# Latent attention stage: the squares of two heads folded into one tile, six sums of products in place of fifteen

**Profiler page.** The page is one execution under the profiler, slowest core; times in us unless marked ns, Lnnn a source line. Parts: engine busy times, 40 slices in busy tenths (PEclk is TensorE's granted clock), DMA queues, the critical chain, the costliest instruction groups (busy, mean ns, idle before and its releaser), DMA issues.

```text
span 1665.2 us, 24509 instructions
## 1 busy us (share of the span) xinstructions
PE 1649.6 (99%) x8381; PEld 1364.1 (82%) x8381; DVE 917.7 (55%) x1732; ACT 792.6 (48%) x1233; POOL 715.0 (43%) x378
## 2 busy tenths in 40 slices
PE   9999999999999999999999999999999999999999
PEld 6788677888988899888888888888888888888887
DVE  6799877559427387746555531154774555555100
ACT  6333566337454545455445433336765545545222
POOL 4344212444644576344444445444402444444445
PEclk9999999999999999999999999999999999999999
DMA  6233211533423210133323333332201233332333
GB/s 215 87 114 107 77 39 47 170 98 105 129 90 100 77 39 26 51 99 92 101 88 101 101 101 101 108 100 89 64 14 58 95 97 92 101 95 94 102 113 113
DMA packets 44381, 153.56 MB, mean 92 GB/s; under 512 B 4976, under 2 KB 5104, under 8 KB 44272
## 3 DMA queue, kind: packets, MB, share of 16 engines
q1 hardware_dynamic: 41184, 145.10, 28.2%
q10 hardware_dynamic: 3120, 7.43, 1.4%
HBM read 150.15 MB, written 2.10 MB: 91 GB/s over the span
## 4 chain that ended last, share of the span: by engine, by line
PE 90%; DVE 5%; issue 2%; ACT 2%; POOL 1%; DMA 0%; POOLq 0%; SPq 0%; ACTq 0%; DVEq 0%
PE DB L776 9%; PE DB L1221 9%; PE DB L1220 9%; PE DB L1219 9%; PE DB L778 9%; PE DB L777 9%; PE DB L1238 5%; PE DB L1240 5%; PE DB L1239 5%; PE SC L913 3%; PE SC L1101 2%; PE DB L935 2%; PE DB L831 2%; PE DB L799 1%; PE DB L801 1%
## 5 line engine op out<-in xcount | busy, mean ns | idle before, releaser
L665 POOL TENSOR_TENSOR WL<-RAW,WH 128x1024 fp32r<-128x1024 f32 x257 | 620.1, 2413 | 893.3 <-ACT WH L1348 890.6
L1348 ACT ACTIVATE WH<-RAW 128x1024 fp32r<-128x1024 f32 x257 | 272.4, 1060 | 577.6 <-PE DB L1240 174.7
L1219 PE MATMUL DB<-XH,WH 128*128 128x512 f32 x640 | 249.0, 389 | 0.0
L1220 PE MATMUL DB<-XL,WH 128*128 128x512 f32 x640 | 249.0, 389 | 0.0
L1221 PE MATMUL DB<-XH,WL 128*128 128x512 f32 x640 | 249.0, 389 | 0.0
L776 PE MATMUL DB<-XH,WH 128*128 128x512 f32 x568 | 228.7, 403 | 1.7 <-DVE XL L2062 0.8
L778 PE MATMUL DB<-XH,WL 128*128 128x512 f32 x568 | 221.8, 390 | 0.0
L777 PE MATMUL DB<-XL,WH 128*128 128x512 f32 x568 | 221.4, 390 | 0.0
L1220 PEld LDWEIGHTS DB<-XL,WH 128*128 128x128 f32 x640 | 120.1, 188 | 25.1
L1219 PEld LDWEIGHTS DB<-XH,WH 128*128 128x128 f32 x640 | 120.1, 188 | 24.9
L1221 PEld LDWEIGHTS DB<-XH,WL 128*128 128x128 f32 x640 | 120.1, 188 | 24.9
(11 more groups left out here) (530 smaller groups left out, 2998.3 us busy)
## 6 DMA issues: line engine op xcount, KB each, us to landing
RAW<-in_stream_dram SPq DMA_DIRECT2D x267, 512.0 KB, 3.5
TP<-in_toep_dram ACTq DMA_DIRECT2D x4, 512.0 KB, 3.5
X<-in_xt_dram ACTq DMA_DIRECT2D x1, 2048.0 KB, 13.9
out_dram<-X SPq DMA_DIRECT2D x8, 256.0 KB, 4.4
X<-in_xt_dram ACTq DMA_DIRECT2D x4, 256.0 KB, 6.7
X<-in_xt_dram SPq DMA_DIRECT2D x4, 256.0 KB, 6.1
MRAW<-in_memt_dram ACTq DMA_DIRECT2D x2, 512.0 KB, 4.6
CONST<-in_consts_dram SPq DMA_DIRECT2D x1, 448.0 KB, 8.9
```

Source lines behind the costliest of these rows:

```text
L665: nc.gpsimd.tensor_tensor(WL[:, s, :], RAW[:, j, :], WH[:, s, :].bitcast(F32), ALU.subtract).then_inc(lo_done, 1)
L1219: mm(o, WH[:, s, c], xh(k), start=(k == 0), stop=False)
L1220: mm(o, WH[:, s, c], xl(k), start=False, stop=False)
L1348: A(WH[:, n % SPLIT, :], RAW[:, n % RING, :], ACT.Copy).then_inc(hi_done, 1)
```

**Old kernel.**

- three timed runs: 1667.03, 1668.63, 1668.53 us (median 1668.53)
- the profiled execution: 1666.99 us, of which 1665.2 us is the span from first to last instruction
- PE, DVE, ACT, POOL busy: 99%, 55%, 48%, 43% of the span
- mean granted PE clock: 0.998 of full

**Reference program.**

```
q = (rms_norm_2(cq, qa_g) @ w_uq).reshape(B, S, MLA_HEADS, MLA_QK)
kv = (rms_norm_2(ckv, kva_g) @ w_ukv).reshape(B, S, MLA_HEADS, MLA_NOPE + MLA_VDIM)
k = jnp.concatenate([k_nope, k_rope], axis=-1)
q = rms_norm_2(q, qn_g)      # y = x * rsqrt(mean(x*x) + eps), over 192 values
k = rms_norm_2(k, kn_g)
```

**Change tried.** The squares of two heads are laid into one tile of two halves: the lower 64 partitions belong to the first head, the upper 64 to the second. For this ACT makes four squares of 64 partitions for each pair of heads (`pair_squares`) in place of two of 128, and DVE adds the two halves of the tile (`fold`). For queries DVE adds the squares of the rotary tile too, which ACT now writes to a tile of its own (RSQ). One sum over BONES then gives both heads (`pair_sum`): three sums for keys, three for queries. The order of heads in the sums of keys changes with it.

```
-                    o = bank_[:, c0 + 8 * (a // 2) + (a % 2) * (part == 0):c0 + 8 * (a // 2) + 8]
-                    mat = BONES[:, 0:P:DH] if part else mat
-                    sum_cols(o, sq, mat, part == 1 and a == 0, part == 0 and a == MLH - 1, 2).then_inc(hs_ss, 1)
...
+            def pair_sum(group, k):
+
+                n = k + 3 * (group == "qn")
+                bank_, c0 = SUMS_AT[group]
+                pe.wait_ge(folded, n + 1)
+                sum_cols(bank_[:, c0 + 8 * k:c0 + 8 * k + 8], fold_at(n)[:, 0, :], BONES[:, 0:P:DH]).then_inc(hs_ss, 1)
...
-            key_sums(0, 1)
+            pair_sum("kn", 0)
             feature_job("qm11", xh, xl)
-            key_sums(2, 3)
+            pair_sum("kn", 1)
...
-            key_sums(4, 5)
+            pair_sum("kn", 2)
...
             packed_job("uqn0", [cq] * 2)
             pe.wait_ge(kn_sum, 1)
-            for k in range(3):
-                head_sum("qn", 2 * k, 1)
             turn(1)
...
             packed_job("uqn1", [cq] * 2)
-            for k in range(2):
-                head_sum("qn", k)
             turn(2)
...
             packed_job("uqn2", [cq] * 2)
             pe.drain().then_inc(arena_free, 1)
-            for k in range(2, 4):
-                head_sum("qn", k)
+            pair_sum("qn", 0)
             for k in range(4, 6):
                 head_spread(f"kn{k}")
             token_job("uv0", *ckv, 384)
-            for k in range(4, 6):
-                head_sum("qn", k)
+            for k in (1, 2):
+                pair_sum("qn", k)
...
+            def pair_squares(n, a, b):
...
+                lower, upper = HALF
+                t = fold_at(n)
+                A(t[lower, 0, :], a[lower, :], ACT.Square)
+                A(t[upper, 0, :], b[upper, :], ACT.Square)
+                A(t[lower, 1, :], a[upper, :], ACT.Square)
+                A(t[upper, 1, :], b[lower, :], ACT.Square).then_inc(half_sq, 1)
...
-                head_square(HEADS[f"qn{2 * k}"][1][1], b[:, :])
+                A(RSQ[k][:, :], b[:, :], ACT.Square)
...
-                for h in (2 * k, 2 * k + 1):
-                    head_square(HEADS[f"qn{h}"][1][0], QN[:, h, :])
+                pair_squares(3 + k, QN[:, 2 * k, :], QN[:, 2 * k + 1, :])
...
+            def fold(n):
+                dve.wait_ge(half_sq, n + 1)
+                t = fold_at(n)
+                last = V.tensor_tensor(t[:, 0, :], t[:, 0, :], t[:, 1, :], ALU.add)
+                if n >= 3:
+                    link(last)
+                    last = V.tensor_tensor(t[:, 0, :], t[:, 0, :], RSQ[n - 3][:, :], ALU.add)
+                last.then_inc(folded, 1)
...
             keys(0, 1)
             rope_low(0)
+            fold(3)
             rope(11, QR[:, 2, :], COSM[:, :], SINM[:, :], TB[:, :], (rot_done, 8))
             keys(2, 3)
             rope_low(1)
+            fold(4)
             keys(4, 5)
+            fold(5)
             rope_low(2)
```

More of the change, by code:

```diff
@@ L185, in plan_heads @@
         for a, name in enumerate(names):
-            if group == "qn":
-                plan[name] = (len(plan), [idx + MLH // 2 + a, idx + a // 2])
+            if group in ("kn", "qn"):
+                plan[name] = (len(plan), [idx + a // 2])
             else:
@@ L344, in build @@
         PT3 = at("PT3", [P, 2, TOK], A0 + 80)
+        RSQ = [at(f"RSQ{k}", [P, TOK], A0 + kb) for k, kb in enumerate((12, 14, 28))]
         QRS = [at(f"QRS{h}", [P, TOK], A0 + kb, F32R) for h, kb in enumerate((38, 40, 42, 84, 86, 70))]
@@ L378, in square_at, with fold_at @@
                 return SQ[:, idx % 2, :]
-            return (SQ[:, 0, :], SQ[:, 1, :], PB[:, 0, :], PB[:, 1, :])[(idx - KN0) % 4]
+            return PB[:, idx - KN0 - 3, :]
+        def fold_at(n):
+            return PB if n in (1, 4) else SQ
         GAIN2 = LBC[:, 8:16]
@@ L463, in build @@
         o_high = sem("o_high")
+        half_sq = sem("half_sq")
+        folded = sem("folded")
         kr_high = sem("kr_high")
@@ L956, in head_sum @@
                 sq = (TMP[:, int(names[a][2]) % 2, :] if group[:2] == "ho" else square_at(idx))[:, 0:P * nt]
-                pe.wait_ge(hs_sq, idx + 1)
-                if group == "qn":
-                    o = bank_[:, c0 + 8 * (a // 2) + (a % 2) * (part == 0):c0 + 8 * (a // 2) + 8]
-                    mat = BONES[:, 0:P:DH] if part else mat
-                    sum_cols(o, sq, mat, part == 1 and a == 0, part == 0 and a == MLH - 1, 2).then_inc(hs_ss, 1)
-                else:
-                    sum_cols(o, sq, mat, part == 0, part == len(idxs) - 1).then_inc(hs_ss, 1)
+                pe.wait_ge(hs_sq, idx + 1 - 3 * (group == "qm1"))
+                sum_cols(o, sq, mat, part == 0, part == len(idxs) - 1).then_inc(hs_ss, 1)
+            def pair_sum(group, k):
[3 more added lines that the diff above has]
+                sum_cols(bank_[:, c0 + 8 * k:c0 + 8 * k + 8], fold_at(n)[:, 0, :], BONES[:, 0:P:DH]).then_inc(hs_ss, 1)
             def head_spread(name, bank_=None):
@@ L1264, in turn @@
                 rotate(9 + k, ROTM, QR[:, k, :], emptied(f"uqr{k // 2}"))
-            def key_sums(*heads):
-                for h in heads:
-                    head_sum("kn", h)
             cq, ckv = (lambda j: CQH[:, j, :], lambda j: CQL[:, j, :]), (lambda j: CKH[:, j, :], lambda j: CKL[:, j, :])
@@ L1401, in head_square @@
             def head_square(idx, src, n=TOK):
[L1402 to L1405, removed]
+                if idx >= KN0:
+                    act.wait_ge(hs_ss, KN0 + 2)
                 elif idx >= 2:
@@ L1409, in head_square @@
                 A(square_at(idx)[:, 0:n], src, ACT.Square).then_inc(hs_sq, 1)
+            def pair_squares(n, a, b):
+                if n < 2:
+                    act.wait_ge(lat_ss, 2)
+                else:
+                    act.wait_ge(hs_ss, KN0 + {2: 1, 3: 3, 4: 5, 5: 6}[n])
+                lower, upper = HALF
[4 more added lines that the diff above has]
+                A(t[upper, 1, :], b[lower, :], ACT.Square).then_inc(half_sq, 1)
             def group_std(group, scale, eps):
@@ L1804, in _ @@
             evacuated("ukn0", 3)
-            for h in range(4):
-                head_square(HEADS[f"kn{h}"][1][0], KN[:, h, :])
+            for k in range(2):
+                pair_squares(k, KN[:, 2 * k, :], KN[:, 2 * k + 1, :])
             for h in range(4, 6):
@@ L1810, in _ @@
             evac("qm10", QM1[:, 0, :])
-            for h in range(4, 6):
-                head_square(HEADS[f"kn{h}"][1][0], KN[:, h, :])
+            pair_squares(2, KN[:, 4, :], KN[:, 5, :])
             for e, r in enumerate(HALF):
@@ L2522, in _ @@
             V.tensor_tensor(KPR[:, :], KPR[:, :], SC[1][:, :], ALU.mult).then_inc(gain_done, 1)
+            def fold(n):
[6 more added lines that the diff above has]
+                last.then_inc(folded, 1)
+            for k in range(2):
+                fold(k)
             dve.wait_ge(sin_done, 2)
@@ L2526, in _ @@
             dve.wait_ge(roped, 9)
+            fold(2)
             for e, r in enumerate(HALF):
@@ L2538, in _ @@
             kn, c = HR[:, GROUPS["kn"][0] % 2, 0:24, 0], SUMS_AT["kn"][1]
-            V.tensor_tensor(kn.rearrange("p (h t) -> p h t", t=NT), SC[0][:, c:c + 24].rearrange("p (h t) -> p h t", t=NT),
-                            KS[:, :, :].broadcast_to([P, MLH, NT]), ALU.add).then_inc(kn_sum, 1)
+            V.tensor_tensor(kn.rearrange("p (k e t) -> p k t e", e=2, t=NT),
+                            SC[0][:, c:c + 24].rearrange("p (k t e) -> p k t e", t=NT, e=2),
+                            KS[:, 0, :].rearrange("p (k t e) -> p k t e", k=1, e=1).broadcast_to([P, 3, NT, 2]), ALU.add
+                            ).then_inc(kn_sum, 1)
             query_sums("qm1")
```

**Outcome.** Change in run time: +0.28%.

The changed kernel takes 1672.53 us (median of 11 runs, 1671.39 to 1674.15), 1.0028 times the time before (95% interval 1.0020 to 1.0036): slower by 4.7 us, 3.3 to 6.0. The two medians by themselves are 4.0 us apart (1672.53 - 1668.53); the ratio is taken over all runs. The profiled execution took 1672.27 us, with a span of 1670.5 us.

What follows compares the result with a forecast made beforehand. DVE as well as PE was taken to be full before the first score: -5.1 + 1.7 + 2.7 + 3.6 + 3.2 - 1.8 = +4.3, taken as +4.0 on 1667.8, giving 1671.8 us; range 1666.0 to 1674.0.

Steps and rivals of the forecast that it cites:

- PE: 5.1 us earlier: Six sums of 0.85 us fewer on PE ahead of `turn(1)`, so it comes 5.1 us sooner.
- DVE's stretch from 24 to about 35 us, without idle time: Expected sign: DVE busy without idle time from `turn(1)` to the queries' factors, about 35 us instead of 24.
- four places: `rope(10)` and folds 3, 4 and 5 on DVE, losing 1.7, 2.7, 3.6 and 3.2 us, raw additions included.
- The turns: DVE operations with both inputs in SBUF and POOL's SBUF operations alternate, each costing both engines' time; 7 us of turns.
- the folds miss POOL: Rival: the folds' additions take no turns with POOL, leaving raw work, -1.0 us; chance 0.21 in whole or part.
- PE's waits: PE waits on DVE: about 2 us before fold 3's sum, 3.5 before spreads of heads 4 and 5, 5 before fold 5's sum.
- ACT at nothing: ACT's 24 half squares replacing 12 full ones, 1.5 us more per pair, costed at nothing, with about 1 us of cover.
- The clock: Rival: after PE idles 5 us, `uv1` at half clock costs 3.6 us more, about 1.5 beside DVE; +6, 1673.8 us.
- clock or ACT on top: Case where PE's lower clock or ACT's longer list adds to the turns' loss, each put at +6; chance 0.12.

Runs made afterwards that it cites:

- e1: Kernel before the change with only the keys folded, the queries keeping their nine sums: 1664.81 us, ratio 0.9981.
- e4: Changed kernel with the six DVE additions of folds 3 to 5 replaced by maxima with one operand in PSUM: 1666.54 us, ratio 0.9991.
- e7: Changed kernel with four extra 128x512 matmuls on PE between the sums of folds 4 and 5, where PE stood idle: 1671.28 us, ratio 1.0018.
- e6: Changed kernel with two ACT squares of 128 partitions per pair of queries instead of four of 64: 1671.68 us, ratio 1.0019.
- e5: Changed kernel with the queries' additions taken off DVE; PE makes three sums per pair of queries instead of one: 1669.24 us, ratio 1.0007.
- e8: As e1, with the sign change of the queries' factors moved behind the second pair of scores: 1663.97 us, ratio 0.9977.
- e9: As e8, with one of two query sums moved from ahead of the spreads into the middle of `uv0`: 1664.38 us, ratio 0.9975.
- e10: As e1, with one query sum moved into the middle of `uv0` and the sign change left in place: 1664.92 us, ratio 0.9977.

**Why the prediction was right.**

Forecast 1671.8 us, slower by 4.0; measured 1672.53, slower by 4.7 (3.3 to 6.0; 4.0 by the medians). The mechanism is the one that was forecast, with one term on top that the sum had left out. Step by step, with distances from KPR where two kernels are compared:

- *PE: 5.1 us earlier.* `rope(10)` begins 36.48 - 31.12 = 5.36 us earlier. Right. The keys' half of it, 2.69 us, is shown by e1.
- *DVE's stretch from 24 to about 35 us, without idle time.* From `rope(10)` to RQM 34.09 instead of 23.31. Right. Its four places: the second operation of `rope(10)` 2.50 us (forecast near 2.4), 1.8 us lost for 1.7; from `rope_low(0)` to the end of `rope(11)` 1172.54 to 1181.45, 8.9 us for 9.1; from `rope_low(1)` to `keys(4, 5)` 1184.24 to 1190.54, 6.3 for 6.5; fold 5 with `rope_low(2)` 1193.30 to 1199.86, 6.6 for 6.6. The line that was L2575 takes 0.18 instead of 2.03 us, as forecast. By DVE alone the queries' factors come 3.4 us later than before (66.70 against 63.32 behind KPR); the working had 4.0 for the first score. One reading of the working was not exact: DVE in the kernel before has 0.55 us of idle time behind 1171.29, for ACT's root ahead of L2574 (1195.76). The changed kernel has 0.35 there.
- *The turns.* e4 shows those of the additions by themselves: 6.6 us. The 1.8 us of `rope(10)` are not among them, since e4 has its 2.50 us too. All in all the stretch to RQM grew by 10.8 us, where the four places had 11.2. The lock of the Trainium skill (SBUF — State Buffer, "SBUF: two separate sides") is borne out: the same operation at the same place takes 0.69 us with one operand in PSUM, and up to 2.78 us with both in SBUF. The rival that the folds miss POOL falls with the rows of 2.74 and 2.78 us and with e4.
- *PE's waits.* Forecast 2, 3.5 and 5 us; measured 2.08, 1.77 + 0.29 = 2.06, and 0.55 (at the sum of fold 4) and 4.55. The middle one was over-sized; why was not tested. In part it is that the sum of fold 3 ahead of it ran at the lower clock: it took 1.75 us as a row, and where it took 1.05, in e7, the wait at the spreads was 2.47 + 0.29 us.
- *ACT at nothing.* A half square is 0.645 us from start to start (0.65 forecast):

```profile
1135.07 0.63 ACT L1415 ACTIVATE SQ<-KN 64x512 f32<-64x512 f32 x1
1135.72 0.63 ACT L1416 ACTIVATE SQ<-KN 64x512 f32<-64x512 f32 x1
```

 For the keys they cost nothing (e1), for the queries 0.48 us at the first score (e6). The term was 0.5 us too small; it lies inside the 3.4 us of DVE above.
- *The clock.* This was kept as a rival and left out of the sum; that is the term that was mis-sized. It came true: behind PE's 4.5 idle us `uv1` ran at half clock, and 1.8 us of it lay behind DVE (forecast 3.6 - 1.5 = 2.1). e7 takes it away and gets 1.76 us back. 3.4 + 1.8 = 5.2 us at the first score; behind KPR the span is 5.4 us longer (535.82 against 530.39). Of the cases that were given chances it is the second, "clock or ACT on top" with 0.12, that the traces show. That the forecast of 4.0 came so near the timed runs is in part luck: DVE's part was taken 0.6 us too large (1.1, if ACT's 0.5 is counted apart) and the clock's at nothing, and the two partly cancel.

What was not separated: the timed runs' 4.7 and the profile's 5.4 us differ by less than the interval, and which holds more exactly stays open.

**What to carry to other kernels.**

Where two engines end a stretch together, a change that moves work from one to the other has to be priced on the one that receives it, with what is in its neighbour's list at that moment: six additions of 0.69 us cost 10.4 us here, and 6.6 of these because both their operands lay in SBUF while POOL worked from SBUF. The same trade is a gain in the part of the kernel where the receiving engine is idle, so split such a change by place and take the half that pays (keys alone: 0.9981). And a wait that appears on PE is priced with what runs behind it at the lower clock, not with its length alone.

**What the runs showed of the hardware beyond that.**

- The granted clock falls without idle time too. In e5 PE was busy for 2.00 of 2.00 us with sums alone, and the clock went from 1.00 to 0.54 and 0.50; behind two sums and two spreads in a row it stood at 0.50 in `uv0`, before, in e1 and in e8, and with one of these sums moved away, in e9 and e10, it stayed at 1.00. The Trainium skill (TensorE: Matmul & The Clock Gate, "The HAM clock gate") says that activity releases the throttle; in these rows the clock fell while PE was busy throughout.
- A tiny operation of DVE with one input can be held by POOL as well. L2575 (TENSOR_SCALAR, 128x24) took 2.03 us before, with its end 0.03 us behind that of a split (1198.13 and 1198.10), and 0.18 in the changed kernel. Not every operation is: the RECIPROCAL of the same size ahead of it (1195.76) kept its 0.30 us beside the same split.
- Executions differ by about 1.5 us ahead of the stage, whatever the kernel. The row KPR stands at 1134.81 us before, and in e1, whose code ahead of it does the same, at

```profile
1136.34 0.69 DVE L2545 TENSOR_TENSOR KPR<-KPR,SC 128x512 f32<-128x512 f32 x1
```

 In the other kernels' profiles it stands at 1134.6 to 1134.8 or at 1136.2 to 1136.4 and nowhere between. An effect of this size is read from distances inside one trace, or from many timed runs.
